# State products of an SSM in 32-column tiles, and attention products of two heads in turn

**Profile.** How to read it: one execution, slowest core, us unless ns; L and a number is a source line. 1 busy time by engine, 2 the same in 40 slices (tenths; PEclk the granted TensorE clock), 3 DMA queues, 4 the chain that set the end, 5 groups by cost and what they waited for, 6 DMA issues and landing times. The chain is left out here.

```text
span 399.0 us, 8243 instructions
## 1 busy us (share of the span) xinstructions
PE 359.9 (90%) x3122; PEld 313.2 (79%) x3122; DVE 316.1 (79%) x676; ACT 197.2 (49%) x423; POOL 64.8 (16%) x58
## 2 busy tenths in 40 slices
PE   0997589998999799999999759999999999899993
PEld 0462379987979597977989758999997988779992
DVE  1648889977899958898599876889699589976863
ACT  2365255365463117787335556427633177863432
POOL 3200000020000370000499800000000000002430
PEclk9999969999999899999999959999999999999998
DMA  8999826799839966953995072391998279522303
GB/s 247 292 349 369 203 60 229 244 169 204 264 101 267 268 176 168 352 125 92 294 301 103 2 235 67 91 167 46 287 176 214 45 202 334 142 64 59 100 2 131
DMA packets 125125, 72.27 MB, mean 181 GB/s; under 512 B 63385, under 2 KB 111605, under 8 KB 124990
## 3 DMA queue, kind: packets, MB, share of 16 engines
q1 hardware_dynamic: 111118, 65.05, 61.3%
q10 hardware_dynamic: 13968, 6.69, 7.3%
HBM read 64.74 MB, written 6.59 MB: 179 GB/s over the span
## 5 line engine op out<-in xcount | busy, mean ns | idle before, releaser
L691 PE MATMUL bank<-h_hi,w_hi 128*128 128x320 f32 x448 | 138.6, 322 | 13.0 <-DVE h_lo L1906 10.7
L691 PE MATMUL bank<-h_lo,w_hi 128*128 128x320 f32 x448 | 134.4, 312 | 0.0
L691 PEld LDWEIGHTS bank<-h_hi,w_hi 128*128 128x128 f32 x448 | 85.6, 191 | 21.0 <-issue 12.4
L691 PEld LDWEIGHTS bank<-h_lo,w_hi 128*128 128x128 f32 x448 | 85.7, 191 | 0.2
L691 PE MATMUL bank<-h_hi,w_lo 128*128 128x320 f32 x448 | 81.8, 312 | 0.0
L1702 DVE TENSOR_TENSOR w_lo<-raw,w_hi 128x1024 fp32r<-128x1024 f32 x50 | 63.0, 1259 | 10.7 <-ACT w_hi L1272 10.4
L691 PEld LDWEIGHTS bank<-h_hi,w_lo 128*128 128x128 f32 x448 | 70.9, 191 | 0.0
L1272 ACT ACTIVATE w_hi<-raw 128x1024 fp32r<-128x1024 f32 x50 | 52.7, 1053 | 31.0 <-DMA raw<-in_w_in 16.9
L2304 POOL TENSOR_TENSOR ga<-xT,fing 128x320 f32<-128x320 f32 x4 | 6.5, 1632 | 141.8 <-DVE xT L2185 141.8
L1452 ACT ACTIVATE R<-R,sm 128x128 f32<-128x128 f32 (+2 forms) x40 | 17.7, 443 | 9.6 <-issue 5.7
L691 PE MATMUL bank<-R,Gm 128*128 128x96 f32 x128 | 17.4, 297 | 3.8 <-DVE R L2039 3.8
(11 more groups left out here) (321 smaller groups left out, 638.1 us busy)
## 6 DMA issues: line engine op xcount, KB each, us to landing
R<-in_w_ada SPq DMA_DIRECT2D x34, 512.0 KB, 6.6
raw<-in_w_in SPq DMA_DIRECT2D x32, 256.0 KB, 5.9
raw<-in_w_in SPq DMA_DIRECT2D x14, 512.0 KB, 6.2
raw<-in_w_out SPq DMA_DIRECT2D x32, 128.0 KB, 3.6
raw<-in_w_out SPq DMA_DIRECT2D x16, 256.0 KB, 4.0
raw<-in_w_ada SPq DMA_DIRECT2D x4, 512.0 KB, 8.2
R<-in_w_in SPq DMA_DIRECT2D x4, 512.0 KB, 11.4
raw<-in_w_glu SPq DMA_DIRECT2D x4, 512.0 KB, 4.4
```

What stands on the lines that cost most here:

```text
L691: return nc.tensor.matmul(out_, lhsT, rhs, start=start, stop=stop, skip_group_check=free)
```

**Timings so far.**

| | before |
|---|---|
| median of 3 runs | 403.72 us (400.57 to 405.64) |
| span of the profiled execution | 399.0 us |
| TensorE busy, matmul | 359.9 us (90%) |
| VectorE busy | 316.1 us (79%) |
| ScalarE busy | 197.2 us (49%) |
| GpSimd busy | 64.8 us (16%) |
| mean granted TensorE clock | 0.970 |

**Task.**

```python
h = rms_norm(x, norm_g) * (1.0 + scale) + shift
q, k, v, za, u, zs = jnp.split(h @ w_in, SPLIT_IDX, axis=-1)
ya = attend(q, k, v, sinks)             # scores, softmax with a sink, values
# SSM: h[t] = a * h[t-1] + B u[t] (complex), y[t] = Re(C h[t]) + d u[t]
ys, hT_re, hT_im = s5_branch(u, h0_re, h0_im, ...)   # then gelu and a GLU
mix = jnp.concatenate([ya * silu(za), ys * silu(zs)], axis=-1)
x = x + gate * (mix @ w_out)
```

**Modification.** The `S` products are made per 32 output rows (a column tile of the array) with the 40 columns of the one group that they belong to, in four jobs instead of eight; ScalarE empties each with one copy. The carried part of `y` takes its states straight from `Hst` in tiles of 64 rows by 32 columns; `Hblk`, its zeros, its two VectorE copies and the padding are gone. The local parts of `y` come first, then the carried ones, the two row halves of the array in turn. As `Ysb`, to which ScalarE copies `y`, shares its memory with `Hst`, those copies now wait for the last `y`. In scores, sample scores and values the two KV heads (two row halves or two column halves) alternate where one followed the other; `sc01` moves behind `y`.

```diff
-                for n in range(8):
-                    job, r, q = f"S{n}", n % 2, n // 2
+                for n in range(4):
+                    job, r, half = f"S{n}", n % 2, n // 2
                     pe.wait_ge(*work.room(l, job))
-                    pe.wait_ge(*work.taken(l, f"WB{n}"))
-                    for i in range(4):
-                        g = 2 * (4 * q + i)
-                        ins = mm(work.bank(l, job)[:, i * NPAIR:(i + 1) * NPAIR], WB[:, q, r, i, :],
-                                 Upad[:, g * J:g * J + NPAIR], True, True)
+                    for q in (2 * half, 2 * half + 1):
+                        pe.wait_ge(*work.taken(l, f"WB{2 * q + r}"))
+                        for i in range(4):
+                            at = (4 * (q % 2) + i) * J
+                            for c in range(4):
+
+                                rows = slice(c * 32, (c + 1) * 32)
+                                ins = mm(work.bank(l, job)[rows, at:at + J], WB[:, q, r, i, rows],
+                                         U[:, 2 * (4 * q + i) + c // 2, :], True, True, True)
                     ins.then_inc(work.filled(l, job), 1)
...
-                        for r in range(2):
-
-                            at = 1280 + (r * NI + i) * 2 * J
-                            mm(work.bank(l, f"y{n}")[:, q * NPAIR:(q + 1) * NPAIR],
-                               Gm[:, r, i, 1:T + 1].rearrange("p t c -> p (t c)"), R1[:, at:at + NPAIR],
-                               r == 0 and q == 0, False, True)
...
+                def carried(tiles, last):
+                    for q in range(4):
+                        for r in range(2):
+                            for c in range(4):
+                                for h, n in tiles:
+                                    i, half, rows = 4 * n + q, slice(h * NST, (h + 1) * NST), slice(c * 32, (c + 1) * 32)
+                                    at = (2 * q + h) * J
+                                    ins = mm(work.bank(l, f"y{n}")[rows, at:at + J],
+                                             Gm[half, r, i, 1 + 2 * c:3 + 2 * c].rearrange("p t c -> p (t c)"),
+                                             Hst[half, r, i, :], False, True, True)
+                                    if (q, r, c) == (3, 1, 3):
+                                        ins.then_inc(work.filled(l, f"y{n}") if last else half_carried, 1)
...
-                pe.wait_ge(H_ready, (l + 1) * 2)
-                carried(0)
-                carried(1)
                 pe.wait_ge(skew_in, (l + 1) * 2 * T * 16)
-                local(0)
-                carried(2)
-                local(1)
-                carried(3)
-                local(2)
-                local(3)
+                for n in range(4):
+                    local(n)
+                pe.wait_ge(H_ready, l + 1)
+                carried(((0, 0), (1, 1)), False)
+                carried(((0, 2), (1, 3)), False)
+                pe.wait_ge(half_carried, 4 * l + 2)
+                carried(((0, 1), (1, 0)), True)
+                pe.wait_ge(half_carried, 4 * l + 4)
+                carried(((1, 2), (0, 3)), True)
+
+                scores([x for i in range(2) for x in (("sc01", 1, None, 2 * i), ("sc10", 0, 0, i),
+                                                      ("sc01", 1, None, 2 * i + 1))])
+                scores([x for i in range(2) for x in (("sc11", 0, 1, i), ("sc12", 1, 0, i))])
+                scores([("sc13", 1, 1, i) for i in range(2)])
...
-                    for kv in range(KV):
-                        for x, (n, tile) in enumerate(parts):
+                    for x, (n, tile) in enumerate(parts):
+                        for kv in range(KV):
                             ins = mm(work.bank(l, job)[kv * HD:(kv + 1) * HD, :], vtok[:, tile, kv * HD:(kv + 1) * HD],
                                      PT[:, n, kv, :], x == 0, x == len(parts) - 1)
...
-                own(tt(Hst[:, :, :, 1:JP:2], Hst[:, :, :, 1:JP:2], prod, ALU.add))
-                dve.wait_ge(hblk_zero, (l + 1) * 2)
-                for h in range(2):
-                    rows = slice(h * NST, (h + 1) * NST)
-                    cp(Hblk[rows, :, :, h, :], Hst[rows]).then_inc(H_ready, 1)
+                tt(Hst[:, :, :, 1:JP:2], Hst[:, :, :, 1:JP:2], prod, ALU.add).then_inc(H_ready, 1)
...
                 act.wait_ge(fin_ready, l + 1)
+                act.wait_ge(*work.ready(l, "y3"))
                 for h in range(2):
                     for n in (2 * h, 2 * h + 1):
                         act.wait_ge(*work.ready(l, f"y{n}"))
```

More of the change, by code:

```diff
@@ L40 @@
 JP = SEQ // T
-PAD = 16
-NPAIR = 2 * J + PAD
 HD = 64
@@ L160, in work_jobs @@
             jobs.append((l + 1, "at0"))
-        jobs += [(l, f"S{n}") for n in range(8)]
+        jobs += [(l, f"S{n}") for n in range(4)]
         jobs += [(l, x) for x in (("kcT0", "kcT1", "rope3", "rope4", "vT", "K0") if l == 0 else
@@ L165, in work_jobs @@
             jobs.append((l + 1, "at1"))
-        jobs += [(l, x) for x in ("ktok", "sc00", "sc01", *[f"y{n}" for n in range(4)],
+        jobs += [(l, x) for x in ("ktok", "sc00", *[f"y{n}" for n in range(4)], "sc01",
                                   "sc10", "sc11", "sc12", "sc13", "ss0", "ss1", "at4", "state")]
@@ L328, in build @@
         u_sb = sb("u_sb", [P, MT, T, J])
-        Upad = sb("U", [P, G * J + NPAIR - 2 * J])
-        U = Upad[:, 0:G * J].rearrange("p (g j) -> p g j", g=G)
+        U = sb("U", [P, G, J])
         HY = sb("HY", [P, 2 * NI * J])
@@ L335, in build @@
         Ssb = R1[:, 0:1280].rearrange("p (r i j) -> p r i j", r=2, i=NI)
-        Hblk = R1[:, 1280:1280 + 2560].rearrange("p (r i h j) -> p r i h j", r=2, i=NI, h=2)
-        Hpad = R1[:, 1280 + 2560:1280 + 2560 + PAD]
         P0 = R1[:, 0:1024].rearrange("p (v i k) -> p v i k", v=KV, i=NQ)
@@ L379, in build @@
             spare.append(Gm[:, :, :, :, :].rearrange("p r i t c -> p (r i t c)")[:, n * D:(n + 1) * D])
-        spare += [R2[:, 3 * D:4 * D], Upad[:, 0:D], u_sb[:, :, :, :].rearrange("p m t j -> p (m t j)")[:, 0:D]]
+        spare += [R2[:, 3 * D:4 * D], U[:, :, :].rearrange("p g j -> p (g j)")[:, 0:D], u_sb[:, :, :, :].rearrange("p m t j -> p (m t j)")[:, 0:D]]
         fin = sb("fin", [P, 2, 1 + NB, NI])
@@ L485, in build @@
         dve_step, act_step, pool_step = sem("dve_step"), sem("act_step"), sem("pool_step")
-        hblk_zero = sem("hblk_zero")
         staged = sem("staged")
@@ L501, in build @@
         wb_ready, g_ready, zeros_set = sem("wb_ready"), sem("g_ready"), sem("zeros_set")
-        H_ready, fin_ready = sem("H_ready"), sem("fin_ready")
+        H_ready, fin_ready, half_carried = sem("H_ready"), sem("fin_ready"), sem("half_carried")
         gate_tanh = sem("gate_tanh")
@@ L569, in skew @@
                 if s == SKEW_AT[l].count(None):
-                    sp.wait_ge(zeros_set, 5)
+                    sp.wait_ge(zeros_set, 3)
                     sp.wait_ge(*work.taken(l, "K0"))
@@ L584, in load_quad @@
                 else:
-                    sp.wait_ge(*work.ready(l, "S7"))
+                    sp.wait_ge(*work.ready(l, "S3"))
                 for unit in chunk_units(x):
@@ L989, in _, with scores, local @@
                     modulations(l, f"za{m}")
-                for kv in range(KV):
[L993 to L1001, removed]
+                def scores(parts):
+                    for job, kv, n, i in parts:
+                        rows = slice(kv * HD, (kv + 1) * HD)
+                        first, keys = (4, P) if n is None else (2, SEQ)
+                        if i == 0:
+                            pe.wait_ge(*work.room(l, job))
+                        q = qT[rows, i, 0:P] if n is None else qT[rows, 2 * n + i, P:SEQ]
+                        ins = mm(work.bank(l, job)[:, i * keys:(i + 1) * keys], q, kT[rows, 0:keys], True, True)
+                        if i == first - 1:
+                            ins.then_inc(work.filled(l, job), 1)
+                scores([("sc00", 0, None, i) for i in range(NQ)])
+                def local(n):
                     pe.wait_ge(*work.room(l, f"y{n}"))
@@ L1005, in carried @@
                         i = 4 * n + q
-                        for r in range(2):
-                            at = 1280 + (r * NI + i) * 2 * J
-                            mm(work.bank(l, f"y{n}")[:, q * NPAIR:(q + 1) * NPAIR],
-                               Gm[:, r, i, 1:T + 1].rearrange("p t c -> p (t c)"), R1[:, at:at + NPAIR],
-                               r == 0 and q == 0, False, True)
[L1013 to L1017, removed]
+                        o = work.bank(l, f"y{n}")[:, q * 2 * J:(q + 1) * 2 * J]
                         for h in range(2):
@@ L1020, in local @@
                                 rows = slice(c * 32, (c + 1) * 32)
-                                ins = mm(o[rows, h * J:(h + 1) * J], Toep[:, 2 * i + h, rows], U[:, 2 * i + h, :],
-                                         False, h == 1, True)
```

(79 more changed lines are left out.)

**Predicted.** The prediction took TensorE to bound the kernel where the change acts, with VectorE close behind. Its terms summed to 29 us, of which it took 17 us because VectorE's slack and other work absorb the rest: about 387 us, range 377 to 397.

**Effect.** New time over old: 1.0547, so slower.

| | before | after |
|---|---|---|
| median | 404.47 us (400.57 to 405.64, 4 runs) | 426.00 us (420.93 to 427.00, 4 runs) |
| ratio of the times | 1 | 1.0547, 95% interval 1.0488 to 1.0607 |
| span of the profiled execution | 399.0 us | 424.6 us (its own time 427.0 us) |
| TensorE busy | 359.9 us | 357.4 us |
| TensorE idle, put down to "issue" | 0.2 us | 27.0 us |

The kernel is 5.5% slower, though TensorE is busy for less time than before. TensorE's groups by shape, kernel after, answer to the earlier trace rows; `L685` is the line of the product helper. After the bar come busy time and mean, after the second bar the idle time ahead of the group and what ended it.

A forecast was written before the change was run, and what follows sets the result against it.

The forecast's parts named there:

- TensorE bounds the kernel here: Carried states to second layer's GLU: TensorE busy 35.50 of 37.00 us, VectorE 30.97; about 6 us can go before VectorE limits.
- the sum: All expected savings over the kernel added up: 29 us, of which 17 us were taken to reach the end.
- `S` and the carried part as 512 tiles each, at the price of the local product: Both become 512 instructions of 40 columns at 6.2 us; S saves 8.7 us, the carried part 11.2, over two layers.
- A slower case if short tiles lower the granted clock: Some 412 us if tiles do not overlap across row halves or short tiles lower the clock; chance of slower 0.04.
- Score and value products halve: The two heads' products overlap on separate array halves; if that halves the 5.9 and 5.7 us rows, 5.8 us go.
- Two copies on VectorE leave the chain: VectorE loses two copies of 0.82 and 0.84 us per layer on the chain that ended last, 3.3 us in all.
- the local parts fill the wait for the states: Local products move ahead of TensorE's wait for the states, filling part of the 3.8 us idle there.

**Why the prediction was wrong.**

The forecast was 387 us (377 to 397), 0.84 for faster; measured were 426.0 us against 404.5, 5.5% slower. **The main cause is the new `y` stage: its many short, narrow products ran TensorE out of instructions and let its clock fall to half.** TensorE waited 27.0 us for instructions, against 0.2 before, and its mean granted clock was 0.910 instead of 0.970. With that stage alone put back as it was, and all else of the change kept, the kernel took 402.6 us, 0.9967 times before.

- *TensorE bounds the kernel here, and VectorE, busy 30.97 of 37.00 us from the states to the GLU, leaves room for about 6 us a layer.* TensorE does bound it, but the limit was tighter than the sum allowed for: with the `y` stage put back, `S` and the products of the heads took less of TensorE, yet the time did not move: TensorE waited 6.6 us for the states instead of 3.8, and 6.1 us for instructions instead of 0.2.
- *`S` and the carried part as 512 tiles each, at the price of the local product, 6.2 us for 512.* This is the step that failed. The count was wrong: the carried part has 1024 over the two layers, so that at this price it saves 5.0 us and not 11.2. The price of one held inside a burst, 128 products in 1.64 us, 13 ns each, but not for a long row of them, and the supply of instructions stood in the sum at nothing. In the kernel before, the local products ran in batches of 64 to 128, mostly between carried products of about 120 ns each, with 0.2 us of waiting for instructions in all. In a row, TensorE ran through 128 products with their loads in 1.64 us, and the next burst of 256 instructions began only 3.5 to 4.0 us after the start of the last. The instruction queue made 35 transfers of 16 KB instead of 25. The Trainium skill, "Runtime: NRT & Kernel Launch", section "Instruction fetch mechanics", tells of refills in blocks of 256 instructions at a cost that is mostly hidden; this trace agrees on the block, and not that it is hidden for products of 13 ns.
- *A slower case if short tiles lower the granted clock, 412 us.* The mechanism was named, given 0.04 and priced too low. The clock was at 0.50 through the scores of the second layer, and the prompt's scores took 16.9 us instead of 9.3, where they took 8.4 us with the `y` stage put back. The pauses are not needed for it. With carried tiles of 64 by 128, `S` and local tiles of 64 columns and no pause for instructions over 1.3 us the kernel took 414.5 us, and the clock fell in the middle of the carried products while TensorE was recorded busy. Streaming 120 columns instead of 40 in those same products kept the clock at 1.00 in the first layer and brought 404.5 us, 10 us less for more work. The Trainium skill, "TensorE: Matmul & The Clock Gate", section "What's actually happening", ties the clock to how busy TensorE has recently been; the trace agrees where TensorE waited, but busy as the records count it is not enough: with carried products cut to 10 columns, 44.9 us of them recorded without a gap had a clock of 0.50.
- *How the 21.5 us divide.* Fewer and wider tiles in `S`, the local and the carried part took the time from 426.0 to 414.5 us, and longer streams from there to 404.5. The last of these kernels still has the new order of the stage and ScalarE's late copies, so the order is not what cost the time. These are differences between kernels, not exact shares: pauses and clock act on each other.
- *Score and value products halve.* Too coarse. Value products of 512 columns gained nothing from taking the two column halves in turn (5.7 to 5.6 us). Short ones did: sample values of 32 columns fell from 5.1 to 2.1 us, and sample scores of 64 columns from 3.5 to 1.3 us with the `y` stage put back. At full clock, in the first layer with the `y` stage put back, 24 prompt scores took 2.99 us, where the same work took about 3.8 before.
- *Two copies on VectorE leave the chain, the local parts fill the wait for the states.* The copies, 3.3 us of the sum, are gone, but the states were no longer what TensorE waited for. In the first layer they were ready at 132.8 us, and TensorE, with the local parts now first, waited until 136.3 us for the transfer that writes their weights (3.8 us); the pauses came after that. VectorE's first wait for a score behind `y` in that layer was 22.7 us; all its waits for these scores were 40.5 us, against 8.0 in the kernel before.

What stays open: how much of the clock's fall in the changed kernel is due to its pauses and how much to its short products, as no run had one without any of the other at that tile. Also open is why the clock fell under products of 40 columns that are recorded busy throughout: the runs show that it did and that longer streams prevent it, not what the chip measures.

**What to carry to other kernels.**

Price a small product by its instructions too: a group's mean from a trace where it stands between long products says what one costs, not what several hundred in a row cost, so count the instructions in a row and compare their run time with the spacing of instruction transfers. Between fewer wide tiles and more narrow ones with as much arithmetic, look at the granted clock as well as the busy time, and at what comes behind: a stage that lets the clock fall is paid for by the next one. And where a second engine is nearly as busy in the same stretch (VectorE 30.97 of 37.00 us here), a saving on the first becomes a wait.

**What the runs showed of the hardware.**

- TensorE ran out of instructions with DMA nearly idle (share 0.03 and less in the second layer, from 324 to 339 us of the changed kernel): bursts of 256 instructions in 1.64 us, starts 3.5 to 3.7 us apart, with one instruction transfer of under 0.1 us between two of them.
- The clock was granted at half for 44.9 us while TensorE was recorded busy without a gap, on products that stream 10 columns for each weight load of 128; products of 120 columns, in the same tile, had the full clock.
- Two row halves in turn, 64 by 128, took 58 ns a product at full clock with 120 columns; products of the whole array with 96 columns took some 120 ns at full clock in the kernel before.
